# Moving the stationary weights of some slots by 0, 16, 48 or -16 bytes within SBUF

## The diff under test

A slot of form ALL_MOVE gets an additional step in words by its number among the slots of this form: 0, 4, 12, -4, and again from the start. So its upper and its lower half lie 0, 16, 48 or -16 bytes from where they lay. 16 of the 62 slots have a step of 0, 16 of 16 bytes, 15 of 48 and 15 of -16. The same step holds for `whi` and `wlo`; `raw`, the tokens and the other two forms stay where they are. No instruction, semaphore or transfer is added, removed or moved in order.

```diff
+STEPS = (0, 4, 12, -4)
...
-        def slot_home(room, p, form):
+        def slot_home(room, p, form, step=0):
...
-            return room[:, HOMES[form][p]:HOMES[form][p] + KT * C]
+            return room[:, HOMES[form][p] + step:HOMES[form][p] + step + KT * C]
+
+        def moved(s):
+            return STEPS[sum(HOME[i] == ALL_MOVE for i in range(s)) % 4] if HOME[s] == ALL_MOVE else 0

         def weight_upper(s):
-            return slot_home(whi, s % 2, HOME[s]).rearrange("p (k c) -> p k c", k=KT)
+            return slot_home(whi, s % 2, HOME[s], moved(s)).rearrange("p (k c) -> p k c", k=KT)

         def weight_lower(s):
-            return slot_home(wlo, s % 2, HOME[s]).rearrange("p (k c) -> p k c", k=KT)
+            return slot_home(wlo, s % 2, HOME[s], moved(s)).rearrange("p (k c) -> p k c", k=KT)
```

## The computation

```python
h = rmsnorm(x, g_pre[i])
(gq, gk, gv, ga, gz, dq, dk, dv, iq, ik, iw, dz, xq, xz, gates) = split_cols(h @ w_in[i])
...
merged = (s_gla * (y_gla @ w_gla_out[i]) + s_dsa * (y_dsa @ w_dsa_out[i])
          + s_mem * (y_mem @ w_x_out[i]))
x = x + rmsnorm(merged @ w_o[i], g_post[i])
...
x = x + rmsnorm_2(swiglu(rmsnorm_2(x, g_ffn_pre[l]), w_ffn_in[l], w_ffn_out[l]), g_ffn_post[l])
```

## Where the time went without the edit

| | us |
|---|---|
| median of 3 runs | 1985.88 |
| lowest, highest | 1977.67, 1987.77 |
| the profiled execution | 1984.77 |
| its span (first to last instruction) | 1982.6 |

### One profiled run, no edit

One profiled execution on the slowest core, in us unless ns is written; L12 is line 12 of the kernel. 1 busy time (PEld: TensorE's weight loads), 2 busy tenths in 40 slices (PEclk: granted clock), 3 DMA queues, 4 the chain that ended last, 5 costly groups with the idle time before them and its releaser, 6 DMA issues.

```text
span 1982.6 us, 32871 instructions
## 1 busy us (share of the span) xinstructions
PE 1947.7 (98%) x13519; PEld 1763.0 (89%) x13519; DVE 1142.9 (58%) x1595; ACT 928.9 (47%) x1647; POOL 148.0 (7%) x149
## 2 busy tenths in 40 slices
PE   8999999999999999999999999999989999999998
PEld 6798988877889778888989899999988798999998
DVE  3375347455343233353353999972377649999623
ACT  4433142355433332355364755552257757556522
POOL 0000000000000000000000233300000003333000
PEclk9999999999999999999999999999999899999999
DMA  6521122211334123332212233332231112333331
GB/s 180 148 86 65 43 85 85 85 64 51 120 109 167 64 107 106 107 116 88 84 44 86 80 124 107 107 128 96 97 117 44 65 64 97 112 120 111 115 111 74
DMA packets 29824, 191.24 MB, mean 96 GB/s; under 512 B 3689, under 2 KB 4841, under 8 KB 8562
## 3 DMA queue, kind: packets, MB, share of 16 engines
q1 hardware_dynamic: 26562, 178.58, 25.5%
q0 software_dynamic: 3120, 10.62, 2.0%
HBM read 185.38 MB, written 3.67 MB: 95 GB/s over the span
## 4 chain that ended last, share of the span: by engine, by line
PE 82%; DVE 11%; ACT 4%; issue 3%; DMA 0%; DVEq 0%; SPq 0%; ACTq 0%
PE PS L611 20%; PE PS L612 20%; PE PS L613 20%; DVE wlo L2776 4%; PE PS L1087 3%; PE PS L1089 3%; PE PS L1090 3%; ACT whi L1601 1%; DVE T L2770 1%; PE PS L948 1%; PE PS L767 1%; PE PS L784 1%; PE PS L1207 1%; PE PS L970 1%; DVE hlo L2425 1%
## 5 line engine op out<-in xcount | busy, mean ns | idle before, releaser
L2378 DVE TENSOR_TENSOR wlo<-raw,whi 128x2048 fp32r<-128x2048 f32 (+2 forms) x117 | 264.9, 2264 | 368.6 <-ACT whi L1601 368.2
L1601 ACT ACTIVATE whi<-raw 128x2048 fp32r<-128x2048 f32 (+2 forms) x250 | 311.7, 1257 | 198.9 <-PE PS L613 186.9
L611 PE MATMUL PS<-hhi,whi 128*128 128x512 f32 (+1 forms) x768 | 310.9, 405 | 2.6 <-DVE hlo L2425 2.4
L613 PE MATMUL PS<-hhi,wlo 128*128 128x512 f32 (+1 forms) x768 | 300.3, 391 | 0.0
L612 PE MATMUL PS<-hlo,whi 128*128 128x512 f32 (+1 forms) x768 | 300.2, 391 | 0.0
L612 PE MATMUL PS<-wlo,ahi 128*128 128x256 f32 x704 | 194.6, 276 | 0.0
L613 PE MATMUL PS<-whi,alo 128*128 128x256 f32 x704 | 194.5, 276 | 0.0
L611 PE MATMUL PS<-whi,ahi 128*128 128x256 f32 x702 | 193.9, 276 | 0.0
L1087 PE MATMUL PS<-shi,whi 128*128 128x256 f32 x640 | 178.6, 279 | 1.1 <-DVE gated_ L2821 1.0
L611 PEld LDWEIGHTS PS<-hhi,whi 128*128 128x128 f32 (+1 forms) x768 | 144.2, 188 | 39.8 <-DVE hlo L2425 5.1
L1089 PE MATMUL PS<-slo,whi 128*128 128x256 f32 x640 | 177.0, 277 | 0.0
(11 more groups left out here) (486 smaller groups left out, 4621.9 us busy)
## 6 DMA issues: line engine op xcount, KB each, us to landing
raw<-in_stream SPq DMA_DIRECT2D x165, 1024.0 KB, 4.8
gpost<-in_gposts POOLq DMA_DIRECT2D x5, 512.0 KB, 6.4
X<-in_x SPq DMA_DIRECT2D x4, 512.0 KB, 6.0
X<-in_x POOLq DMA_DIRECT2D x1, 2048.0 KB, 10.5
out<-X SPq DMA_DIRECT2D x4, 512.0 KB, 2.6
bias_line<-linet POOLq DMA_DIRECT2D x1, 1536.0 KB, 35.1
tbias<-bias_line POOLq DMA_DIRECT2D x1, 1024.0 KB, 6.8
memx<-in_mem POOLq DMA_DIRECT2D x1, 1024.0 KB, 5.5
```

Source lines behind the costliest of these rows:

```text
L611: (in_halves if opens else nc.tensor.matmul)(out, lh, rh, start=(k == 0), stop=False)
L613: return nc.tensor.matmul(out, ll, rh, start=False, stop=(k == n_k - 1))
L1601: return nc.scalar.activation(out_, in_, func, scale=scale)
L2378: V_.tensor_tensor(weight_lower(s)[:, :, cols_], raw[:, s % 2, :, cols_], weight_upper(s)[:, :, cols_], ALU.subtract)\
```

## Timing with the edit

Run time stayed within half a per cent, up by 0.28%.

| | before | after |
|---|---|---|
| median, us | 1982.80 (18 runs) | 1988.43 (18 runs) |
| lowest, highest | 1977.67, 1989.62 | 1984.33, 1993.32 |
| the profiled execution | 1984.77 | 1986.91 |
| its span | 1982.6 | 1985.0 |

The ratio is 1.0028, with a 95% interval of 1.0019 to 1.0037. The changed kernel is slower by 5.6 us. That lies inside the range of the prediction and inside the 0.5% that was called no change, and yet it is no zero: the interval leaves out 1. So two things are to be explained: why the time hardly moved, and where the 5.6 us come from, which the prediction's sum doesn't have.

The account below looks back on a forecast made before the run. TensorE's own stream was taken to bound the kernel, with weights there in time. Terms of 0 from the stream, 0 to 2.8 us from pauses and under 1 us from writers gave 1985.9 us, range 1975 to 1996 us.

Parts of the forecast that it names:

- the prediction's sum: Whole kernel: 0 from the stream, 0 to 2.8 us from pauses, under 1 us from the writers; 1985.9 us predicted.
- Weight loads under a running stream: ALL_MOVE matmuls with 512 columns: each load is hidden with some 109 ns to spare, so its place costs 0.
- the main point: TensorE's stream: its excess of 1/16 comes from the streaming side; in ALL_MOVE slots the change touches the stationary side alone.
- the doubling of a load: Upper bound in moved ALL_MOVE slots: a load of 236 ns against 226.7, 9.3 ns a matmul, 20.5 us in all.
- the rival of the clash: ALL_MOVE matmuls: stream reads and loads meet in memory and the step parts them; up to 29.5 us faster, 1956.4 us; chance 0.06.
- the equal sixteenths: Streams of 512 and 256 columns both take 1/16 more than at 2.4 GHz: 226.7 over 213.3 ns, 113.3 over 106.7.
- Weight loads after a pause: First load after other work in moved slots isn't covered; taken as 0, at the most 2.8 us.
- the pieces of 64 bytes: Supposed: a load goes by 16 columns, 8 pieces from a multiple of 64 bytes, 9 from elsewhere, 15 ns each.
- The writers: ScalarE's copy into `whi`, VectorE's subtraction into `wlo`: 0 each, 2% as bound (1.8 and 2.1 us of engine time).
- The load longer than its stream: Moved ALL_MOVE slots: a load takes 236 ns, each matmul waits 9.3 ns; 20.5 us slower, 2006.4 us; chance 0.05.
- The clock: Whole run: lower-clock stretches and small waits fall differently, 1976 to 1996 us; chance beyond 10 us 0.06 faster, 0.06 slower.
- The sign named in advance: Whole run: wrong if time leaves 1975 to 1996 us while ALL_MOVE start-to-start distances differ between steps; 226.7 ns expected at all.

Follow-up runs that it names:

- e5_both64: Changed kernel with all 62 ALL_MOVE slots at 64 bytes and a 64-byte pad ahead of `K`, moving the tokens too; 2023.19 us, 1.0203 to before.
- e2_all48: Changed kernel with a single step of 48 bytes in all 62 ALL_MOVE slots; 2000.89 us, 1.0076 to before.
- e6_tokens64: Changed kernel with all steps 0 and a 64-byte pad ahead of `K`, so only the tokens and tiles behind move; 2030.36 us, 1.0241 to before.
- e1_all16: Changed kernel with a single step of 16 bytes in all 62 ALL_MOVE slots; 1996.12 us, 1.0054 to before.
- e7_lower48: Changed kernel with 48 bytes for the lower halves of all ALL_MOVE slots, upper halves as before; 2001.34 us, 1.0089 to before.

## Afterwards

### Why the prediction was right, and where not

**The time and the sum.** 1985.9 us was the forecast, 1988.43 the median. The forecast of no change over 0.5% held. The sum had 0 from the stream; it is +6.2 us there, and the rest of the sum was right. That the total stayed small is in part luck: 15 slots lie at +48 and pay in full, the 16 at +16 pay in part of their matmuls, and -16 costs next to nothing.

**Weight loads under a running stream: the step that failed in the mechanism.** The working was that a hidden load with 109 ns to spare can't move anything until it takes over 226.7 ns, and, ahead of that, that what lengthens the stream comes from its streaming side alone. The length of the load is not what counts. At +48, +64 and -32 bytes the matmul takes 233.3 ns without any sign of a load as long as that; and `e5_both64` takes the loss back with the loads left in their slow places. One part of the main point stands: in none of the thirteen other kernels does an undisturbed stretch go more than 0.1 ns below 226.7, so the excess of a sixteenth over 213.3 ns is not removed by any place tried. The conclusion from it, that the stationary side can't matter, was drawn from two streams that both happened to lie at a good place of their form. The earlier trace rows could not show what a bad place costs; but the earlier trace rows, 117.9 ns beside 113.3 for the same form, was a sign that the stream has more than one level at one place, and it was read as the limit of the load and no further.

The bound was put at the doubling of a load, 9.3 ns a matmul; the measured 6.6 ns lies inside, by another mechanism, and only a part of the moved slots pay it.

**The rule on the ports.** The Trainium skill says in "TensorE: Matmul & The Clock Gate", in its part on what happens when a matmul is issued, that streaming operand and weight load have independent read ports and that a load takes no read bandwidth from the running matmul. The traces don't agree that a hidden load leaves the stream alone: 226.7 ns become 233.3 when only the place of the loads changes. The measurement decides; whether it happens at the ports, no run shows. The prediction held the rule against the rival of the clash, with the equal sixteenths as agreement. Nothing was gained, as the rule had it, but the equal sixteenths were no sign of independence, as the same two forms at other places show. The Trainium skill's lines of 16 bytes ("SBUF — State Buffer", specifications) give no reason for the difference either: all steps are whole lines, and +48 is slow while -16 is not.

**Weight loads after a pause.** 0 was taken, 2.8 us the upper end. The distances next to pauses give -0.3 us in all. The first distance behind a pause, which the pieces of 64 bytes would lengthen by some 15 ns, grows in the mean by 0.2 to 0.9 ns, at step 0 as at the three others (75 pauses). The pieces are not seen. What a pause does at +16 instead, to choose the level of the 30 matmuls behind it, had no term in the sum.

**The writers.** 0 for each, with 2% as the bound: 1917 became 1915 ns and 2291 stayed. Right, and `e2_all48`, as slow between the writes as under them, shows that the writes have no part in the loss.

**The rivals.** The clash that the step removes: wrong in its sign, since no step goes below 226.7 ns; but its thought, that reads of the stream and loads can meet by their places, is nearer to what was found than the main point was. The load longer than its stream: no; it would have made every moved slot 236 ns, and -16 is 226.7. The clock: right in size. Profiled executions of the other kernels had between 10 and 27 us at the lower level, and the pair of before and after differs by up to 5 us for that reason alone. The other half of that rival, slots with 256 columns that change between 113.3 and 117.9 ns, came to little: the mean of the TOKENS_STAY distances is the same before and after, and that of HALF_MOVE and the feed-forward products rises by 0.3 ns, some 1 us.

**The sign named in advance.** "I am wrong if the time leaves 1975 to 1996 us while those distances differ between the steps." The time stayed and the distances differ, where 226.7 ns had been expected at every step: right in the time because a term that was thought to be zero came out small. With 48 or 64 bytes in all slots the same reasoning would have given 1985.9 us again, and those kernels took 2000.89 and 2000.17 us, outside the range.

### What to carry to other kernels

A weight load that is hidden in time is not free: where it lies against the operand that streams at that moment can cost 3% of each matmul with 512 columns (226.7 to 233.3 ns) and 5% with 256 (113.3 to 119.2), so when a tile is added or moved ahead of others, the distances from start to start of each form are to be read again. A mean over the whole run hides this; slots of the same form compared with each other, end to end, show it to some 0.1 ns over 192 distances. And when two streams agree with a rule, it is worth asking what both have in common besides the rule.

### What the runs showed of the hardware

- A tile of 64 bytes that nothing reads or writes, put ahead of others, made the kernel 2.4% slower (`e6_tokens64`), by shifting the places of tokens against weights.
- 0 bytes apart goes well with 512 columns (226.7 ns) and badly with 256 (119.9 against 113.8); 64 bytes apart it is the other way round (233.3 against 226.7, and 113.8).
- A stream at +16 bytes apart runs at 226.7 or at 233.3 ns, for as long as no pause comes, and may change its level at a pause (`e1_all16`).
- A third of the loads moved by 48 bytes (`e7_lower48`) costs 13.2 of the 16.3 us that moving all of them costs, spread over all three matmuls of a product.
